# Hybrid attention, RWKV-7 and mixture-of-experts layer on one core: level tables loaded in the projection, the first block's keys before its decays, the merge's first loads in the mixer's last step

## The chip, the cores and the metric

The kernel is one program on one NeuronCore of a Trainium2 chip, written instruction by instruction for the five engines: TensorE (PE in the profile; PEld is its weight load), VectorE (DVE), ScalarE (ACT), GpSimd (POOL) and SyncE (SP), which only issues DMAs here. The metric is the device time of one execution in microseconds.

## The reference

```python
h  = concatenate([meta, x])                                   # 16 + 1024 tokens, D = 1024
cols = rmsnorm(h, norm_mix_g) @ w_in                           # q/k/v, RWKV columns, gates
att_out  = sliding_window_attention(q, k, v, sinks) @ w_o_attn  # window 128, 8 heads, 2 kv heads
rwkv_out = rwkv7_time_mix(...) @ w_o_rwkv                       # 8 heads of 64, state per head
#   w = -softplus(-(w0 + tanh(xw) @ w_decay_up)) - 0.5 ; decay = exp(-exp(w))
#   a = sigmoid(a0 + xa @ w_aaa_up)
#   kk = k * k_k ;  kk = kk / max(sqrt(sum(kk * kk)), 1e-12) ; k = k * (1 + (a - 1) * k_a)
#   S_t = S * decay + (S @ -kk) (kk * a)^T + v k^T ; y = S_t r
merged = sigmoid(gates[0]) * att_out + sigmoid(gates[1]) * rwkv_out
h = h + merged @ w_out
h = h + hierarchical_moe(rmsnorm(h, norm_ffn_g))                # top-1 group, top-2 of 8 experts
return rmsnorm(h, norm_final_g)[:, 16:]
```

## The kernel before

The program is a row of stages, each a block with one instruction stream per engine; the next stage begins when all streams of the last one are through. `norm_and_turn` normalises and transposes the tokens. `project` multiplies them with 36 column chunks of `w_in` (20 for the mixers, kept in the tile `cT`, and 16 for the gates, stored to memory as `gates`). `mix` runs both token mixers over nine blocks of 128 tokens. `merge` multiplies with the two output projections, eight column chunks of 128, and gates them. Then follow `route`, `experts` and `combine`. Matrix products are made in three passes of a high part and a remainder: ScalarE copies a tile to its high part (`wh`, `ah`), VectorE subtracts it (`wl`, `al`).

In `project`, SP loads the mixers' tables first (`load_mix_tables`, lines 268 to 277, counted on the semaphore `mix_par`), then the weights of chunk 2 and on (line 265), each when VectorE is through with the chunk two before. `wup`'s two loads stand behind chunk 19's weights. VectorE's loop does two chunks a turn: the weights' remainder of the chunk two ahead (line 400), then the token shift (lines 407 and 410). A chunk's weights have to be split before TensorE can begin it.

In `mix`, SP's stream begins with the loads of the level masks (`c_lev`, into the space of the attention logits `lg`) and of `id64` (lines 543 and 544), then the first bias. The masks say which entries a doubling step of the triangular inverse writes. All other engines first wait for `mix_par` to reach 17 loads (line 567 on ScalarE, after it three memsets of VectorE; 740, 965, 981). VectorE then scales the parameters (741, 742), converts the masks to bytes (744) and forms one more parameter (746); ScalarE waits for that last one (line 722). GpSimd fills the two identity tiles (`unit`, line 953).

Block 0 is prepared ahead of the loop: ScalarE's `stage_low` (tanh of the low-rank columns, 583), TensorE's `low_rank` (990) into banks 0 and 1, ScalarE's `low_rank` (tanh out of the banks, 611 and 614), VectorE's `decays` (754 to 759: scale, running sum, centring) and `keys` (767, 769), TensorE's `key_sums` (997, bank 0, after ScalarE has read that bank), VectorE's `key_norm` (774, 776), ScalarE's `key_norm` (root, 628), TensorE's `key_norms` (1003), VectorE's `factors` (780 to 789), `key_products` (793, 794) and `reads` (798, 799). ScalarE does `stage_v` (604, 605) and the four exponentials of `decays` (619 to 623) between its tanh and its root. `ar` and `bt` start TensorE's pair products of the block (1023). Each of the steps 0 to 7 of `body` also prepares the next block; step 8, the last, prepares none. Semaphores order all this, and each engine goes through its stream in the order written.

SP also writes zeros to `x_slots` and `y_rows` during the steps (lines 556 to 562), out of the padding columns of `cT`, and waits for all of them at its end. `sg` counts ScalarE's gate stage (589), `st` its attention stage, `va` its value stage; the last of each belongs to block 8 and is done in step 7.

In `merge`, SP's stream begins with the weights of chunk 0 (1244, 1245, tile `w_merge`) and two pairs of gates (1248; into the chunks `CH_K`, `CH_V` and `CH_WA`, `CH_G` of `cT`). Then, for each further chunk, it waits for the remainder of the chunk before and loads the next. ScalarE splits the weights (1291) and the mixers' results (1297), VectorE takes the remainders (1310, 1318), TensorE multiplies (1280), VectorE gates (1328, 1330).

Of the kernel before, what the change touches and what calls it, by code (L numbers as in the profile page):

```python
# [28 lines left out]
P = 128  # L29
# [238 lines left out]
def load_mix_tables(sp, t, d):  # L268

    for n in ("headones", "upper", "lower", "reset"):  # L270
        sp.dma_start(t[n], d["c_" + n]).then_inc(t["mix_par"], 16)
    sp.dma_start(t["gup"], d["w_gate_up"][0]).then_inc(t["mix_par"], 16)

    for at, n in ((0, "w0"), (1, "a0"), (2, "k_k"), (3, "k_a"), (5, "ln_x_g"), (6, "ln_x_b")):
        sp.dma_start(t["par"][:, at], d[n].rearrange("l (c p) -> p (l c)", p=P), allow_slow_non_contiguous=True).then_inc(t["mix_par"], 16)
    sp.dma_start(t["par"][:, 4], d["r_k"].rearrange("l (c a) k -> (a k) (l c)", a=2), allow_slow_non_contiguous=True).then_inc(t["mix_par"], 16)
    sp.dma_start(t["sink"], d["attn_sinks"][0:1, :].broadcast_to([P, HEADS])).then_inc(t["mix_par"], 16)


def project(nc, sems, t, d):  # L280
# [9 lines left out]
    with ExitStack() as ctx:  # L290
# [105 lines left out]
        def _(v):  # L396
# [23 lines left out]
            with v.Fori(0, MIXED) as i:  # L420
                for u in range(2):
                    low(2 * i + u + 2, u)
                    shift(2 * i + u, u)
            with v.Fori(MIXED, STEPS - 1) as i:
                for u in range(2):
                    low(2 * i + u + 2, u)


def mix(nc, sems, t, d):
# [18 lines left out]
    with ExitStack() as ctx:  # L448
# [3 lines left out]
            t[n] for n in ("headones", "upper", "lower", "reset", "wup", "gup", "par", "sink"))  # L452
        lev, id64 = sb("lev", [P, 2 * len(LEVELS) + 1, HD], U8), sb("id64", [P, HD])
        hw0, ha0, kkw, hka, rkw, lng, lnb, omk = (par[:, n] for n in range(8))
# [4 lines left out]
        lg = sb("lg", [P, HEADS, BAND])  # L459
        lev_in = lg[:, :, :].rearrange("p h k -> p (h k)")[:, 0:(2 * len(LEVELS) + 1) * HD].rearrange("p (l j) -> p l j", j=HD)  # L460
        st8 = sb("st8", [P, 7, HEADS])
# [80 lines left out]
        def _(sp):  # L542
            sp.dma_start(lev_in, d["c_lev"]).then_inc(t["mix_par"], 16)
            sp.dma_start(id64[:, :], d["c_id64"]).then_inc(t["mix_par"], 16)

# [15 lines left out]
            for k in range(SURE + 2 * (NBLK - 2), BLOCKS):  # L561
                sp.dma_start(yz[k], zeros).then_inc(t["x_zeroed"], 16)
            sp.wait_ge(t["x_zeroed"], 16 * ((ROOM + TOPK * SEQ) // P + BLOCKS - SURE))

        @block.scalar
        def _(act):
# [154 lines left out]
            link = Chain(act, s["a"], base)  # L721
            act.wait_ge(s["init"], 7)
            stage_low(0, first=True)
            low_rank(0)
            stage_v(0)
            decays(0)
            key_norm(0)
            base += link.n
# [7 lines left out]
        def _(v):  # L736
# [6 lines left out]
            v.wait_ge(s["init"], 5)  # L743
            v.tensor_copy(lev[:, :, :], lev_in).then_inc(s["init"], 1)
            v.wait_ge(s["init"], 6)
            v.tensor_scalar(omk, hka, -1.0, 1.0, ALU.mult, ALU.add).then_inc(s["init"], 1)
            v.wait_ge(s["init"], 7)
            v.sem_inc(s["fin"], 1)
# [21 lines left out]

            def key_norm(j):

                v.wait_ge(s["ss"], 2 * j + 1)
                v.tensor_scalar(kn8, bank[0][:, 0:HEADS], 1e-24, None, ALU.max).then_inc(s["rn"], 1)
                v.wait_ge(s["rn"], 3 * j + 1)
                v.reciprocal(kn8, kn8).then_inc(s["rn"], 1)
# [155 lines left out]

            link = Chain(v, s["v"])
            decays(0, link)
            keys(0, link)
            key_norm(0)
            factors(0, link)
# [42 lines left out]
        def _(pe):  # L980
# [12 lines left out]

            def key_sums(j):
                pe.wait_ge(s["kkr"], j + 1)
                for p in range(PAIRS):
                    last = pe.matmul(bank[0][:, 2 * p:2 * p + 2], kp[:, p], headones[:, 0:P:HD], start=True, stop=True)
                last.then_inc(s["ss"], 1)
# [207 lines left out]

            low_rank(0)
            pe.wait_ge(s["th"], 4)
            key_sums(0)
            key_norms(0)  # L1210
# [4 lines left out]


def merge(nc, sems, t, d):

    gl0, gl1, ah_done, al_done, gm, dn = sems(*(f"g_{k}" for k in "gl0 gl1 ah al gm dn".split()))

# [5 lines left out]
    with ExitStack() as ctx:  # L1226
# [8 lines left out]
        source = [CH_Q + k for k in range(K2)] + [CH_RR + k for k in range(K2)]  # L1235
        gates = d["gates"].rearrange("(b n p) j -> n p b j", p=P, b=2)
        woa = d["w_o_attn"].rearrange("l (c p) n -> p (l c) n", p=P)
        wor = d["w_o_rwkv"].rearrange("l (c p) n -> p (l c) n", p=P)
        block = ctx.enter_context(nc.Block())

        @block.sync
        def _(sp):
            def load_weights_out(j):
                sp.dma_start(w[:, 0:K2], woa[:, :, j * P:(j + 1) * P]).then_inc(ld, 16)
                sp.dma_start(w[:, K2:], wor[:, :, j * P:(j + 1) * P]).then_inc(ld, 16)

            def load_gates(j):
                sp.dma_start(tiles[j % 2], gates[j]).then_inc((gl0, gl1)[j % 2], 16)

            load_weights_out(0)  # L1250
            load_gates(0)
            load_gates(1)
            for j in range(1, KD):
                sp.wait_ge(wl_done, SPENT + j)
                load_weights_out(j)
                if j > 1:
                    sp.wait_ge(dn, 2 * (j - 1))
                    load_gates(j)
                if 3 <= j < 7:
# [25 lines left out]
        def _(act):  # L1285
            def high(j):
                act.wait_ge(ld, SPENT_LD + 32 * (j + 1))

                if j >= 2:
                    act.wait_ge(mm, SPENT + 2 * (j - 1))  # L1290
                act.activation(wh[:, j % 2], w[:, :, :], ACT.Copy).then_inc(wh_done, 1)

# [786 lines left out]
def program(nc, d):  # L2079
    with ExitStack() as ctx:  # L2080
# [13 lines left out]
        with nc.sbuf_tensor("cT", [P, CHUNKS, TP], F32) as cT:  # L2094
            t["cT"] = cT
            t["w_in_loaded"] = sems("w_in_0", "w_in_1")
            t["mix_par"], t["x_zeroed"] = sems("mix_par", "x_zeroed")
            with ExitStack() as mixers:

                for n, shape in (("headones", [P, P]), ("upper", [P, 2, P]), ("lower", [P, P]), ("reset", [P, PAIRS * P]),  # L2100
                                 ("wup", [P, 2, RD]), ("gup", [P, RD]), ("par", [P, 9, PAIRS]), ("sink", [P, HEADS])):
                    t[n] = mixers.enter_context(nc.sbuf_tensor(n, shape, F32))[:]
                with ExitStack() as inner:
                    for n, shape, dt in (("xh", [P, KD, TG], F32R), ("xl", [P, KD, TG], F32R), ("w_in_sb", [P, 2, KD, P], F32)):
                        t[n] = inner.enter_context(nc.sbuf_tensor(n, shape, dt))
# [45 lines left out]
```

## Time and profile before

| | us |
|---|---|
| median of 3 runs | 1660.4 (1656.0 to 1661.2) |
| the profiled execution's own time | 1664.63 |
| its span, first to last instruction | 1662.1 |
| TensorE matmuls busy | 1436.2 (86%) |
| VectorE busy | 758.5 (46%) |
| ScalarE busy | 601.5 (36%) |
| mean granted TensorE clock | 0.933 |

A row of the timeline is an instruction, or several alike in a row: its start in us from the span's start, its length, engine and line, what it writes and reads, and in brackets how long the engine had been idle and what released it. An issue of a DMA stands under SPq with the time that the issue took, not the transfer. A row of windows gives each engine's busy time in a stretch; its PEclk is the granted share of TensorE's full clock, 1.00 for 2.4 GHz and 0.50 for 1.2 GHz.

### The profile page before, as it was taken

The page shows a single profiled execution, that of the slowest core. Times are in us where ns is not written, and L with a number is a line of the kernel's source. Part 1 is how long each engine was busy: PE and PEld are TensorE (multiplying, and loading weights), DVE is VectorE, ACT ScalarE, POOL GpSimd, SP SyncE. Part 2 cuts the span into 40 slices and gives each one's busy share as a digit, 9 for nine tenths or more (in the row PEclk, how much of TensorE's full clock was granted, in tenths as well). Part 3 has the DMA queues.
Part 4 walks back from the last instruction along what each step waited for, and adds up shares of the span by engine and source line. Part 5 has one row for each costly group of instructions (what it writes and reads, how often), then busy time and mean ns, then how long its engine had stood idle before and what let it go on. Part 6 is the DMA issues. An engine that isn't in the chain of part 4 may idle for free. (4 is left out here: it accounts for less than half of the span.)

```text
span 1662.1 us, 30539 instructions
## 1 busy us (share of the span) xinstructions
PE 1436.2 (86%) x12046; PEld 1120.8 (67%) x12046; DVE 758.5 (46%) x1463; ACT 601.5 (36%) x1178; POOL 71.0 (4%) x94
## 2 busy tenths in 40 slices
PE   2799999999947888878888879989939999999956
PEld 2799999888836766666666657868834666655532
DVE  3423333101046666566666636445634444444435
ACT  6211111211124645655665453214412333333314
POOL 0000000000001001101100100000110000000011
PEclk9899999999968899999899799989969999999978
DMA  3211111233111453255147305524449999999946
GB/s 129 60 49 50 38 57 51 76 101 101 63 49 30 102 130 82 49 130 125 43 93 165 68 24 181 202 70 156 192 195 418 390 390 392 388 393 390 391 168 244
DMA packets 230988, 267.00 MB, mean 161 GB/s; under 512 B 147552, under 2 KB 193248, under 8 KB 217584
## 3 DMA queue, kind: packets, MB, share of 16 engines
q1 hardware_dynamic: 226288, 248.86, 44.4%
q0 software_dynamic: 4608, 16.78, 2.6%
q8 instruction: 74, 1.21, 0.3%
q14 instruction: 18, 0.15, 0.0%
HBM read 185.92 MB, written 79.69 MB: 160 GB/s over the span
## 5 line engine op out<-in xcount | busy, mean ns | idle before, releaser
L344 PE MATMUL proj_ps<-xh,wh 128*128 128x348 f32 (+1 forms) x736 | 255.7, 347 | 8.0 <-DVE wl L400 8.0
L344 PE MATMUL proj_ps<-xh,wl 128*128 128x348 f32 (+1 forms) x736 | 255.8, 348 | 0.0
L344 PE MATMUL proj_ps<-xl,wh 128*128 128x348 f32 (+1 forms) x736 | 255.7, 347 | 0.0
L1788 PE MATMUL hh_ps<-w_gu,xT 128*128 128x512 f32 x512 | 228.5, 600 | 3.2 <-DMA w_gu<-in_e_up 3.2
L400 DVE TENSOR_TENSOR wl<-w_in_sb,wh 128x1024 fp32r<-128x1024 f32 x36 | 44.0, 1226 | 292.5 <-ACT wh L362 292.5
L1788 PEld LDWEIGHTS hh_ps<-w_gu,xT 128*128 128x128 f32 x512 | 96.3, 193 | 112.9 <-issue 109.2
L344 PEld LDWEIGHTS proj_ps<-xh,wh 128*128 128x128 f32 x736 | 138.8, 189 | 19.5 <-DVE wl L400 8.4
L344 PEld LDWEIGHTS proj_ps<-xh,wl 128*128 128x128 f32 x736 | 138.9, 189 | 11.3
L344 PEld LDWEIGHTS proj_ps<-xl,wh 128*128 128x128 f32 x736 | 139.0, 189 | 10.8
L368 ACT ACTIVATE raw<-proj_ps 128x1044 f32<-128x1044 f32 x20 | 20.9, 1046 | 194.0 <-PE proj_ps L344 194.0
L1942 DVE TENSOR_TENSOR wd_low<-w_dn,wd_high 128x2048 fp32r<-128x2048 f32 x32 | 73.4, 2292 | 28.3 <-ACT wd_high L1862 28.3
L1935 DVE COPY y<-y_ps 128x512 f32<-128x512 f32 x64 | 41.3, 686 | 78.9 <-PE y_ps L1808 78.9
L1853 ACT ACTIVATE sg_e<-hh_ps 128x256 f32<-128x256 f32 x32 | 12.3, 384 | 155.7 <-PE hh_ps L1788 155.7
L373 ACT ACTIVATE raw<-proj_ps 128x1024 f32<-128x1024 f32 x16 | 16.4, 1027 | 136.5 <-PE proj_ps L344 136.5
L1862 ACT ACTIVATE wd_high<-w_dn 128x1024 fp32r<-128x1024 f32 x64 | 63.8, 1048 | 0.0
L1280 PE MATMUL mrg_ps<-ah,wh_m 128*128 128x512 f32 x128 | 50.6, 395 | 10.1 <-DVE al L1318 10.1
L1806 PE MATMUL y_ps<-wd_high,hT 128*128 128x512 f32 x128 | 54.1, 423 | 4.7 <-DVE wd_low L1942 4.7
L1925 DVE SCALAR_TENSOR_TENSOR sg_e<-sg_e,hh_ps 128x256 f32<-128x256 f32 x32 | 13.5, 421 | 85.7 <-ACT sg_e L1853 85.6
L1780 PEld LDWEIGHTS x_ps<-ident,xr 128*128 128x128 f32 x256 | 34.0, 192 | 26.8 <-issue 14.9
L1808 PE MATMUL y_ps<-wd_high,hT_low 128*128 128x512 f32 x128 | 51.5, 402 | 0.0
L1807 PE MATMUL y_ps<-wd_low,hT 128*128 128x512 f32 x128 | 51.0, 399 | 0.0
L1280 PE MATMUL mrg_ps<-ah,wl_m 128*128 128x512 f32 x128 | 50.3, 393 | 0.0
(334 smaller groups left out, 2597.7 us busy)
## 6 DMA issues: line engine op xcount, KB each, us to landing
w_gu<-in_e_gate SPq DMA_DIRECT2D x32, 1024.0 KB, 7.3
w_gu<-in_e_up SPq DMA_DIRECT2D x32, 1024.0 KB, 9.8
w_dn<-in_e_down SPq DMA_DIRECT2D x32, 1024.0 KB, 12.1
x_slots<-cT SPq DMA_DIRECT2D x48, 512.0 KB, 7.0
w_in_sb<-in_w_in SPq DMA_DIRECT2D x36, 512.0 KB, 4.0
xr<-x_slots SPq DMA_DIRECT2D x32, 512.0 KB, 13.2
y_rows<-y SPq DMA_DIRECT2D x32, 512.0 KB, 12.6
bias<-in_c_bias SPq DMA_DIRECT2D x8, 1088.0 KB, 5.9
```

The lines of the kernel that those rows point to most:

```text
L344: last = pe.matmul(ps[:, u, g, 0:width], a[:, u, k], b[:, k, at:at + width], start=(k == 0 and a is wh and b is xh), stop=(k == KD - 1 and ...
L368: act.activation(raw[:, u, 1:1 + TG].rearrange("p (g j) -> p g j", g=NGROUPS), ps[:, u, :, 0:GROUP], ACT.Copy).then_inc(ev, 1)
L400: v.tensor_tensor(wl[:, u], w[:, u], wh[:, u].bitcast(F32), ALU.subtract).then_inc(wl_done, 1)
L1280: last = pe.matmul(ps[:, b], x[:, j % 2, k], y[:, k, rows], start=(k == b * K2 and x is wh and y is ah), stop=(k == (b + 1) * K2 - 1 and y ...
L1780: last = pe.transpose(ps_x[:, k], xr[u][:, k:D:KD], ident[:, :])
L1788: last = pe.matmul(ps_h[:, u % 2].rearrange("p a f -> p (a f)"), xT[:, u % 2, k], w[:, u, :, k], start=(k == 0), stop=(k == KD - 1))
L1806: pe.matmul(ps_y[:, c], hT[:, u % 2, k], wdh[:, u % 2, k, c], start=(k == 0), stop=False)
L1807: pe.matmul(ps_y[:, c], hT[:, u % 2, k], wdl[:, u % 2, k, c], start=False, stop=False)
L1808: last = pe.matmul(ps_y[:, c], hTl[:, u % 2, k], wdh[:, u % 2, k, c], start=False, stop=(k == FK - 1))
L1862: act.activation(wdh[:, u % 2, k], wd[:, u, k], ACT.Copy).then_inc(wd_high, 1)
L1935: v.tensor_copy(y[:, u % 2, c], ps_y[:, c]).then_inc(ye, 1)
L1942: v.tensor_tensor(wdl[:, u % 2], wd[:, u], wdh[:, u % 2].bitcast(F32), ALU.subtract).then_inc(wd_low, 1)
```

## The change

Three things are moved. First, `c_lev` and `id64` are loaded with the other tables of the mixers in the projection, into tiles of their own, and VectorE converts the masks there, between its two loops; `mix_par` still counts 17 loads. The conversion goes from the mixer's start, and the counts of `init` with it.

Second, for block 0 alone, VectorE does `keys` and `key_norm` ahead of `decays`, TensorE puts the key sums into bank 2 and ahead of its wait for ScalarE's reading of bank 0, and ScalarE does its root ahead of `stage_v` and the exponentials.

Third, SP loads the merge's first weights (into the chunk `CH_G` of `cT`) and its first pair of gates at the end of its stream in `mix`, after the zero writes, when `sg`, `st` and `va` say that block 8's columns have been read. The merge's SP then loads chunk 1's weights at once, and the second pair of gates when the remainder of chunk 0 is done, since that pair overwrites `CH_G`.

```diff
@@ load_mix_tables
+    sp.dma_start(t["lev_in"][:, :, :], d["c_lev"]).then_inc(t["mix_par"], 16)
+    sp.dma_start(t["id64"], d["c_id64"]).then_inc(t["mix_par"], 16)
@@ project, VectorE
                     low(2 * i + u + 2, u)
                     shift(2 * i + u, u)
+            v.wait_ge(t["mix_par"], 16 * MIX_LOADS)
+            v.tensor_copy(t["lev"][:, :, :], t["lev_in"][:, :, :])
             with v.Fori(MIXED, STEPS - 1) as i:
@@ mix, SP
-            sp.dma_start(lev_in, d["c_lev"]).then_inc(t["mix_par"], 16)
-            sp.dma_start(id64[:, :], d["c_id64"]).then_inc(t["mix_par"], 16)
...
             sp.wait_ge(t["x_zeroed"], 16 * ((ROOM + TOPK * SEQ) // P + BLOCKS - SURE))
+            sp.wait_ge(s["sg"], NBLK - 1)
+            load_w_merge(sp, t, d, cT[:, CH_G, 0:SEQ].rearrange("p (c j) -> p c j", j=P), 0)
+            sp.wait_ge(s["st"], 5 * (NBLK - 1))
+            sp.wait_ge(s["va"], 2 * NBLK)
+            load_gate_pair(sp, t, d, cT[:, CH_K:CH_K + 2, 0:SEQ], 0, t["gates_loaded"])
@@ mix, ScalarE
-            act.wait_ge(s["init"], 7)
+            act.wait_ge(s["init"], 6)
             stage_low(0, first=True)
             low_rank(0)
+            key_norm(0)
             stage_v(0)
             decays(0)
-            key_norm(0)
@@ mix, VectorE
-            v.tensor_copy(lev[:, :, :], lev_in).then_inc(s["init"], 1)
+            v.tensor_scalar(omk, hka, -1.0, 1.0, ALU.mult, ALU.add).then_inc(s["init"], 1)
             v.wait_ge(s["init"], 6)
-            v.tensor_scalar(omk, hka, -1.0, 1.0, ALU.mult, ALU.add).then_inc(s["init"], 1)
-            v.wait_ge(s["init"], 7)
...
-                v.tensor_scalar(kn8, bank[0][:, 0:HEADS], 1e-24, None, ALU.max).then_inc(s["rn"], 1)
+                v.tensor_scalar(kn8, bank[n][:, 0:HEADS], 1e-24, None, ALU.max).then_inc(s["rn"], 1)
...
-            decays(0, link)
             keys(0, link)
-            key_norm(0)
+            key_norm(0, 2)
+            decays(0, link)
             factors(0, link)
@@ mix, TensorE
             low_rank(0)
+            key_sums(0, 2)
             pe.wait_ge(s["th"], 4)
-            key_sums(0)
             key_norms(0)
@@ new helpers
+def load_w_merge(sp, t, d, w, j):
+    for n, first in (("w_o_attn", 0), ("w_o_rwkv", RD // P)):
+        wo = d[n].rearrange("l (c p) n -> p (l c) n", p=P)
+        sp.dma_start(w[:, first:first + RD // P], wo[:, :, j * P:(j + 1) * P]).then_inc(t["w_in_loaded"][0], 16)
+def load_gate_pair(sp, t, d, tile, j, loaded):
+    sp.dma_start(tile, d["gates"].rearrange("(b n p) j -> n p b j", p=P, b=2)[j]).then_inc(loaded, 16)
@@ merge, SP
-            load_weights_out(0)
-            load_gates(0)
-            load_gates(1)
-            for j in range(1, KD):
+            sp.wait_ge(ld, SPENT_LD + 32)
+            load_w_merge(sp, t, d, w, 1)
+            sp.wait_ge(wl_done, SPENT + 1)
+            load_gate_pair(sp, t, d, tiles[1], 1, gl1)
+            for j in range(2, KD):
                 sp.wait_ge(wl_done, SPENT + j)
...
@@ merge, ScalarE and VectorE: chunk 0 is read from CH_G
-                act.activation(wh[:, j % 2], w[:, :, :], ACT.Copy).then_inc(wh_done, 1)
+                act.activation(wh[:, j % 2], w[:, :, :] if j else first, ACT.Copy).then_inc(wh_done, 1)
-                v.tensor_tensor(wl[:, j % 2], w[:, :, :], wh[:, j % 2].bitcast(F32), ALU.subtract).then_inc(wl_done, 1)
+                v.tensor_tensor(wl[:, j % 2], w[:, :, :] if j else first, wh[:, j % 2].bitcast(F32), ALU.subtract).then_inc(wl_done, 1)
```

## Rows read from the trace of the kernel before

**Rows 1.** Timeline, mixer's start; columns: start, length (us), engine, line, operation, [idle, releaser].

```profile
467.19 0.27 DVE L739 MEMSET S_m<- 128x256 f32 x1
...
469.50 0.93 ACT L572 ACTIVATE kb<-cT 64x16 f32<-64x16 f32 x4 [6.30 <-DMA id<-in_c_id]
...
469.54 0.61 POOL L953 COPY T_m<-id 128x512 f32<-128x512 f32 x1 [469.12 <-DMA id<-in_c_id]
469.59 0.58 DVE L742 TENSOR_SCALAR par<-par 128x4 f32<-128x4 f32 x1
...
470.20 0.88 DVE L744 CAST lev<-lg 128x704 uint8<-128x704 f32 x1
...
471.41 0.31 ACT L583 ACTIVATE lora<-cT 64x128 f32<-64x128 f32 x1 [0.68 <-DVE par L746]
...
472.19 2.08 PE L990 MATMUL mix_ps<-lora,wup 64*128 64x128 f32 x16 [2.29 <-ACT lora L584]
...
475.29 1.16 ACT L614 ACTIVATE tha<-mix_ps,par 128x128 f32<-128x128 f32 x4
475.45 0.43 DVE L754 TENSOR_SCALAR lw<-th 128x512 f32<-128x512 f32 x1 [4.16 <-ACT th L611]
...
478.81 0.21 ACT L619 ACTIVATE el<-cs 128x4 f32<-128x4 f32 x1 [1.64 <-DVE lw L759]
...
480.43 1.84 PE L997 MATMUL mix_ps<-headones,kp 128*128 128x2 f32 x8 [6.16 <-DVE kp L769]
480.59 1.28 ACT L628 ACT_TABLE_LOAD   x1
...
482.75 0.63 ACT L628 ACTIVATE kp<-st 128x512 f32<-128x512 f32 x1 [0.87 <-DVE st L776]
...
484.58 0.69 DVE L780 TENSOR_TENSOR kk<-kk,mix_ps 128x512 f32<-128x512 f32 x1 [1.87 <-PE mix_ps L1003]
...
488.12 0.69 DVE L793 TENSOR_TENSOR bt<-th,em 128x512 f32<-128x512 f32 x1
...
490.67 0.80 PE L1023 MATMUL mix_ps<-ar,bt 64*128 64x256 f32 x2 [6.13 <-DVE ar L799]
```

**Rows 2.** Timeline, mixer's step 0: a table load and ScalarE's tanh behind it.

```profile
496.10 1.28 ACT L583 ACT_TABLE_LOAD   x1
...
497.39 0.31 ACT L583 ACTIVATE lora<-cT 64x128 f32<-64x128 f32 x1
```

**Rows 3.** Windows, key sums and steps 3 and 7: busy (x instructions), clock, DMA.

```profile
480.00:483.00 3.00, 1.84 (x8) 1.78 (x8) 0.66 (x3) 2.11 (x4) 0.00 (x0) 0.50 0.00 0
652.70:710.50 57.80, 47.07 (x869) 37.59 (x869) 37.26 (x81) 33.79 (x81) 4.82 (x7) 0.94 0.40 93
885.10:946.20 61.10, 52.03 (x869) 41.77 (x869) 37.30 (x81) 33.77 (x81) 4.82 (x7) 0.86 0.66 155
```

**Rows 4.** Timeline, step 7's last zero writes and last gate operation.

```profile
918.75 5.77 SPq L562 DMA_DIRECT2D y_rows<-cT  x2
...
946.00 0.31 ACT L589 ACTIVATE sg<-sg 128x128 f32<-128x128 f32 x1
```

**Rows 5.** Timeline, start of the merge.

```profile
992.19 0.41 SPq L1244 DMA_DIRECT2D w_merge<-in_w_o_attn  x1
...
996.40 1.06 ACT L1291 ACTIVATE wh_m<-w_merge 128x1024 fp32r<-128x1024 f32 x1 [6.94 <-DMA w_merge<-in_w_o_rwkv]
...
999.46 0.77 PE L1280 MATMUL mrg_ps<-ah,wh_m 128*128 128x512 f32 x1 [10.14 <-DVE al L1318]
```

**Rows 6.** Timeline, start of the stage behind the merge.

```profile
1090.47 0.37 SPq L1378 DMA_DIRECT2D w_router<-in_w_grp  x1
...
1090.65 2.00 ACT L1409 ACTIVATE msh<-cT 128x1024 fp32r<-128x1024 f32 x2 [19.33 <-ACTq L1403]
```

**Rows 7.** Timeline, start of the projection: chunk 2's weights, issue and first use.

```profile
58.91 1.24 SPq L265 DMA_DIRECT2D w_in_sb<-in_w_in  x2
...
67.57 1.05 ACT L362 ACTIVATE wh<-w_in_sb 128x1024 fp32r<-128x1024 f32 x1
```

More of the change, by code:

```diff
@@ L452, in mix @@
             t[n] for n in ("headones", "upper", "lower", "reset", "wup", "gup", "par", "sink"))
-        lev, id64 = sb("lev", [P, 2 * len(LEVELS) + 1, HD], U8), sb("id64", [P, HD])
+        lev, id64 = t["lev"], t["id64"]
         hw0, ha0, kkw, hka, rkw, lng, lnb, omk = (par[:, n] for n in range(8))
@@ L459, in mix @@
         lg = sb("lg", [P, HEADS, BAND])
-        lev_in = lg[:, :, :].rearrange("p h k -> p (h k)")[:, 0:(2 * len(LEVELS) + 1) * HD].rearrange("p (l j) -> p l j", j=HD)
         st8 = sb("st8", [P, 7, HEADS])
@@ L769, in keys, with key_norm @@
                 v.tensor_tensor(kp[:, :, :], kk[:, :, :], kk[:, :, :], ALU.mult).then_inc(s["kkr"], 1)
-            def key_norm(j):
+            def key_norm(j, n=0):
                 v.wait_ge(s["ss"], 2 * j + 1)
-                v.tensor_scalar(kn8, bank[0][:, 0:HEADS], 1e-24, None, ALU.max).then_inc(s["rn"], 1)
+                v.tensor_scalar(kn8, bank[n][:, 0:HEADS], 1e-24, None, ALU.max).then_inc(s["rn"], 1)
                 v.wait_ge(s["rn"], 3 * j + 1)
@@ L933, in _ @@
             link = Chain(v, s["v"])
+            keys(0, link)
+            key_norm(0, 2)
             decays(0, link)
-            keys(0, link)
-            key_norm(0)
             factors(0, link)
@@ L992, in low_rank, with key_sums @@
                             last.then_inc(s["mmw"], 1)
-            def key_sums(j):
+            def key_sums(j, n=0):
                 pe.wait_ge(s["kkr"], j + 1)
                 for p in range(PAIRS):
-                    last = pe.matmul(bank[0][:, 2 * p:2 * p + 2], kp[:, p], headones[:, 0:P:HD], start=True, stop=True)
+                    last = pe.matmul(bank[n][:, 2 * p:2 * p + 2], kp[:, p], headones[:, 0:P:HD], start=True, stop=True)
                 last.then_inc(s["ss"], 1)
@@ L1214, in _ @@
             body(NBLK - 1, last_block=True)
+def load_w_merge(sp, t, d, w, j):
[4 more added lines that the diff above has]
+    sp.dma_start(tile, d["gates"].rearrange("(b n p) j -> n p b j", p=P, b=2)[j]).then_inc(loaded, 16)
 def merge(nc, sems, t, d):
-    gl0, gl1, ah_done, al_done, gm, dn = sems(*(f"g_{k}" for k in "gl0 gl1 ah al gm dn".split()))
+    gl0 = t["gates_loaded"]
+    gl1, ah_done, al_done, gm, dn = sems(*(f"g_{k}" for k in "gl1 ah al gm dn".split()))
     ld, wh_done, wl_done, mm = t["w_in_loaded"][0], t["w_high"], t["w_low"], t["chunk_done"]
@@ L1235, in merge @@
         source = [CH_Q + k for k in range(K2)] + [CH_RR + k for k in range(K2)]
-        gates = d["gates"].rearrange("(b n p) j -> n p b j", p=P, b=2)
-        woa = d["w_o_attn"].rearrange("l (c p) n -> p (l c) n", p=P)
-        wor = d["w_o_rwkv"].rearrange("l (c p) n -> p (l c) n", p=P)
+        first = cT[:, CH_G, 0:SEQ].rearrange("p (c j) -> p c j", j=P)
         block = ctx.enter_context(nc.Block())
@@ L1242, in _ @@
         def _(sp):
[L1243 to L1248, printed above, removed]
-            load_weights_out(0)
-            load_gates(0)
-            load_gates(1)
-            for j in range(1, KD):
+            sp.wait_ge(ld, SPENT_LD + 32)
[3 more added lines that the diff above has]
+            for j in range(2, KD):
                 sp.wait_ge(wl_done, SPENT + j)
[L1255 to L1258, printed above, removed]
+                load_w_merge(sp, t, d, w, j)
+                sp.wait_ge(dn, 2 * (j - 1))
+                load_gate_pair(sp, t, d, tiles[j % 2], j, (gl0, gl1)[j % 2])
                 if 3 <= j < 7:
@@ L2096, in program @@
             t["w_in_loaded"] = sems("w_in_0", "w_in_1")
-            t["mix_par"], t["x_zeroed"] = sems("mix_par", "x_zeroed")
+            t["mix_par"], t["x_zeroed"], t["gates_loaded"] = sems("mix_par", "x_zeroed", "gates_loaded")
             with ExitStack() as mixers:
                 for n, shape in (("headones", [P, P]), ("upper", [P, 2, P]), ("lower", [P, P]), ("reset", [P, PAIRS * P]),
-                                 ("wup", [P, 2, RD]), ("gup", [P, RD]), ("par", [P, 9, PAIRS]), ("sink", [P, HEADS])):
+                                 ("wup", [P, 2, RD]), ("gup", [P, RD]), ("par", [P, 9, PAIRS]), ("sink", [P, HEADS]), ("id64", [P, HD])):
                     t[n] = mixers.enter_context(nc.sbuf_tensor(n, shape, F32))[:]
+                t["lev"] = mixers.enter_context(nc.sbuf_tensor("lev", [P, 2 * len(LEVELS) + 1, HD], U8))
                 with ExitStack() as inner:
-                    for n, shape, dt in (("xh", [P, KD, TG], F32R), ("xl", [P, KD, TG], F32R), ("w_in_sb", [P, 2, KD, P], F32)):
+                    for n, shape, dt in (("lev_in", [P, 2 * len(LEVELS) + 1, HD], F32), ("xh", [P, KD, TG], F32R), ("xl", [P, KD, TG], F32R), ("w_in_sb", [P, 2, KD, P], F32)):
                         t[n] = inner.enter_context(nc.sbuf_tensor(n, shape, dt))
```

## The prediction, made before the changed kernel was run

> **What bounds the kernel now.** I read the timeline of the two places that the change touches, since the page's chain of work only reaches the last stage. In each row the bracket names what ended the idle time. At the mixer's start [rows 1] the reader is to see that four engines begin together at 469.50 to 469.59, released by the landing of the identity table `id64`, while VectorE had its memsets done by 467.46: a transfer ends last. From there to the first pair products (490.67) one chain runs through all engines, each idle while the next works: ScalarE's tanh, TensorE's low-rank products, VectorE's decays, then its keys, TensorE's key sums, ScalarE's root, TensorE's key norms, VectorE's factors. Nothing in it waits for a transfer after 469.6. Steps 1 to 8 of the mixer repeat such a chain (two middle ones stand in [rows 3]). The merge's start is read last [rows 5]: the first weights are issued at 992.19, ScalarE splits them at 996.40, TensorE starts at 999.46; again a transfer ends last. So the change touches two stretches in which the whole core waits for one thing, and time taken out there moves everything behind it forward.
>
> **Part 1, the tables.** Removed from the mixer's start: two DMA issues, their landing, and the 0.88 us conversion of the level masks [rows 1]. What is late next? ScalarE needs the third memset (467.19+0.27 = 467.46). It then does the four `kb` copies and the `vtok` copy, which took from 469.50 to 470.73 (the tanh's row says that 0.68 us of idleness began then), 1.23 us. The parameter operations on VectorE, 0.17 to 0.58 each, three of them, end by about 468.5 without the conversion, so they are no longer last. The tanh starts at 467.50+1.23+0.02 = 468.75, not 471.41: **2.66 us** saved.
>
> One cost is not in the trace. GpSimd's two `unit` copies (0.61 each) now start with the block, beside the memsets. Where they run beside VectorE now, an operation of 128x4 took 0.58 and ended with the first copy [rows 1]. Bounds: nothing, or both copies, 1.22 us lost; a gain is excluded, since the memsets already run alone. I take nothing, because the row that was held back is a tensor_scalar and not a memset. The Trainium skill (SBUF — State Buffer, Who interferes with whom) says that a VectorE instruction with at most one SBUF input outside the two-port modes does not contend with GpSimd: by it the loss is nothing, by the row alone up to 1.22; no run here shows a memset beside a copy.
>
> In the projection the two issues stand ahead of chunk 2's weights on SP's queue: about 1.0 us more than 58.91, while ScalarE first reads those weights at 67.57 [rows 7]. A load of 512 KB would have to take over 7 us to be late, and TensorE would still have chunk 1 to do. The conversion goes into VectorE's stream behind chunk 19's shift, with a wait for all 17 table loads. Queued behind that wait are the remaining weight remainders, and TensorE behind those. But the last two table loads are issued ahead of chunk 20's weights on the same queue, and VectorE has already used chunk 20's and 21's weights there. Cost zero; without that cover it would be 0.88 once.
>
> **Part 2, keys ahead of decays.** Nothing is computed less; the order changes, and the key sums go to bank 2, so they need not wait until ScalarE has read bank 0. From the tanh at 468.75, all by [rows 1] shifted by 2.66: low-rank products 469.53 to 471.61; key sums right behind them (1.84, since the keys, started by 468.5, need some 1.6, from about 478.8 to 480.43) to 473.45; VectorE's clamp and reciprocal 0.44 (482.27 to 482.71), so 473.89. Its decays, 475.45 to 478.81 (ScalarE's release), 3.36 us, now run to 477.25. Meanwhile ScalarE ends `tha` at 473.79, loads the root's table (1.28) to 475.07, and root plus transposes take 1.87 (482.71 to 484.58), to 476.94: 0.31 before VectorE wants them. Factors to pair products take 490.67-484.58 = 6.09, giving **483.34**. Against 490.67 that is 7.33, of which 2.66 belong to part 1 and **4.67** to the order.
>
> The cover to watch is ScalarE: the root now stands between tanh and exponentials, so a second table load is needed. `stage_v` (476.45 to 477.17, 0.72) follows the root (0.63), at 475.70, to 476.42; table load to 477.70; the four exponentials 1.78 (478.81 to 480.59), to 479.48. Their reader, the product `bt`, comes 3.54 (484.58 to 488.12) after the factors' start, at 480.79. Slack 1.31. In return the tanh that now loads its table at 496.10 needs none; but it lies beside TensorE's work, so nothing is gained. These TensorE prices are those of a granted clock of 0.50, the lower level of 1.2 GHz, as around the key sums [rows 3]; should they already run at 2.4 GHz, at most half of 1.84, 0.9 us, would come on top. I take nothing.
>
> What a switch costs: the load's row is 1.28, and the tanh behind it starts 1.29 after the load did [rows 2]. The Trainium skill (ScalarE: Activation LUTs, What ACT_TABLE_LOAD costs) adds a drain and states about 2.66 us per switch, and asks to batch functions by set, which this order breaks. By the page the exponentials would end near 482.24 and the factors be held too, some 1.5 us lost; here the row shows no drain.
>
> **Part 3, the merge's first data.** The loads move behind the zero writes, the last of which is issued by 924.5, and behind `sg`, whose last step ends at 946.31 [rows 4]. Then they have 45 us until the merge, where they took some 4.2. ScalarE no longer waits: at the next stage's start, where nothing is loaded first, it began 0.18 after SP's first issue (1090.47 to 1090.65) [rows 6]. So its split starts at 992.37, not 996.40: **4.03 us**. Remainders, activations' splits and TensorE hang on it in the same order, so TensorE starts at 995.43, with the lower clock as before. The second gate pair now waits for the first remainders (about 994.7, not 993.2); its reader comes only after chunk 0's work and chunk 1's first half, over 10 us later. Chunk 1's weights are issued earlier. Cost: zero, and late gates would cost what they are late. The moved transfers, 1.5 MB in the last step, could slow it. Bounds: nothing, as step 3 [rows 3], with zero writes in it, is no longer than its like; or one step's difference, 3.3 (below). I take nothing.
>
> **Sum.** 2.66+4.67+4.03 = 11.36. The profiled execution took 1664.63 (span 1662.1 and 2.5 around it), so it becomes 1653.3. It stands 4.2 above the median of the runs, 1660.4; from that I forecast **1649.0**.
>
> **Rivals.**
> (a) The table switch is longer than its row. Two loads of twice 1.28: key norms at 478.22, exponentials at 482.05, `bt` 1.3 late: 1650.3. Against it: [rows 2]. The page of the Trainium skill named above has the same mechanism. Chance 0.05.
> (b) One of the two starts keeps its length: the merge's ScalarE is held by something else (1653.0), or the first step's order is given back, VectorE's queue simply being the longest (1653.7). For it: slack is only 0.31 at the key norms. Against: each price is a whole idle stretch. Chance 0.12.
> (c) The clock. Steps with the same work took 57.8 at a granted clock of 0.94 and 61.1 at 0.86 [rows 3], so a step can cost 3.3 more by where it stays at 1.2 GHz, and a shift of 7 us may move that. Two steps more like the long one: 11.36-6.6, 1655.6. Chance 0.07. The long one like the short one: 1645.7. Chance 0.08.
> (d) Slower: the same mechanism in all six other middle steps, +19.8-11.4 = +8.4, 1668.8. It decides from the fourth on (13.2 against 11.36). For it: the long step exists, and it comes last. Against: the five not shown are within 1 us of the short one. Chance 0.04.
> (e) The change doesn't do what it says: a wait among the moved ones (VectorE's for the tables, SP's for `sg`) is late and holds its queue, and what was saved is waited for elsewhere, 1660. Chance 0.02.
>
> **How the numbers follow.** The forecast has 0.62. The range: downwards the better clock, 3.3, and about one more for the spread of the runs (1656.0 to 1661.2); upwards 1.2 for GpSimd, 1.3 for the switch and 4.0 for one start not gained, 6.5 together: 1644.5 to 1656. About 0.3%, 5 us, is what a measurement of this kernel can tell from no change. Faster by that means under 1655.4: forecast, (a), (b) and the good half of (c), 0.87, less some for noise: 0.85. Within it: the bad half of (c), (e) and noise, 0.10. Slower: (d) and a little, 0.05.
>
> **What would show it.** Right: no engine waits for a DMA at the mixer's start; first tanh about 1.6 after the start of the state's memset; the pair products about 16.1 after it (23.5 now); two table loads before the exponentials and none before the next tanh; the merge's ScalarE about 0.2 after SP, TensorE 3.1 later. Wrong: `bt` waiting for exponentials, the factors for key norms, the state's memset longer than 0.27, or middle steps over 59 at a clock below 0.90.

## The result, and the profile after

| | before | after |
|---|---|---|
| first comparison, median of 4 executions each | 1659.27 (1656.0 to 1661.2) | 1645.95 (1645.65 to 1647.84) |
| its profiled execution (span) | 1664.63 (1662.1) | 1646.13 (1643.7) |
| all executions of the kernel, median | 1658.6 (74, 1651.5 to 1666.4) | 1647.8 (22, 1641.5 to 1658.3) |
| mean granted TensorE clock of the profiled execution | 0.933 | 0.940 |

The ratio of the first comparison is 0.9917, with a 95% interval of 0.9897 to 0.9937: 13.3 us by the medians, where 11.4 were forecast. Two more sets of the same kernel gave 0.9938 (0.9914 to 0.9962) and 0.9935 (0.9914 to 0.9956); the medians over all executions lie 10.8 us apart.

The mixer's start, in the timeline of the changed kernel (columns as in [rows 1], whose lines these answer to):

```profile
466.14 0.61 POOL L957 COPY T_m<-id 128x512 f32<-128x512 f32 x1 [465.73 <-POOLq L292]
...
466.30 0.51 DVE L743 MEMSET kb<- 128x544 f32 x1 [23.35 <-PEq L292]
466.70 0.60 POOL L957 COPY TT_m<-id 128x512 f32<-128x512 f32 x1
...
466.96 0.27 DVE L745 MEMSET S_m<- 128x256 f32 x1
467.15 0.19 DVE L747 TENSOR_SCALAR par<-par 128x8 f32<-128x8 f32 x1
...
467.32 0.93 ACT L578 ACTIVATE kb<-cT 64x16 f32<-64x16 f32 x4 [4.33 <-DVE S_m L745]
467.44 0.17 DVE L750 TENSOR_SCALAR par<-par 128x4 f32<-128x4 f32 x1
...
468.56 0.31 ACT L589 ACTIVATE lora<-cT 64x128 f32<-64x128 f32 x1
...
471.36 1.86 PE L1001 MATMUL mix_ps<-headones,kp 128*128 128x2 f32 x8
...
473.26 0.17 DVE L778 TENSOR_SCALAR st<-mix_ps 128x8 f32<-128x8 f32 x1 [3.90 <-PE mix_ps L1001]
...
473.62 1.28 ACT L634 ACT_TABLE_LOAD   x1
...
474.92 0.63 ACT L634 ACTIVATE kp<-st 128x512 f32<-128x512 f32 x1
...
475.69 1.09 PE L1007 MATMUL mix_ps<-ident,kp 128*128 128x128 f32 x4 [2.46 <-ACT kp L634]
...
476.28 1.28 ACT L625 ACT_TABLE_LOAD   x1
476.81 0.69 DVE L784 TENSOR_TENSOR kk<-kk,mix_ps 128x512 f32<-128x512 f32 x1
...
478.73 0.61 ACT L629 ACTIVATE cs<-tmp 128x512 f32<-128x512 f32 x1
...
480.35 0.69 DVE L797 TENSOR_TENSOR bt<-th,em 128x512 f32<-128x512 f32 x1
...
482.90 1.22 PE L1027 MATMUL mix_ps<-ar,bt 64*128 64x256 f32 x4 [6.13 <-DVE ar L803]
```

GpSimd, TensorE, VectorE and SP start at 466.1 to 466.3, and no releaser is a transfer any more. ScalarE is released by the state's memset, and its tanh starts at 468.56, 1.60 after that memset began (4.22 in [rows 1]). The key sums follow at 471.36, the root at 474.92 between two table loads, and the first pair products at 482.90, 15.94 after the memset, where [rows 1] have 23.48.

The next tanh, which needed a table load in [rows 2], in the same timeline:

```profile
488.32 0.30 ACT L589 ACTIVATE lora<-cT 64x128 f32<-64x128 f32 x1
```

It has none ahead of it. Windows of the steps 4, 7 and 8, the last (columns as in [rows 3], which have steps 3 and 7):

```profile
702.50:760.60 58.10, 47.07 (x869) 37.70 (x869) 37.26 (x81) 33.83 (x81) 4.82 (x7) 0.94 0.40 94
877.40:935.00 57.60, 48.78 (x869) 39.36 (x869) 37.32 (x81) 33.68 (x81) 4.83 (x7) 0.91 0.70 164
935.00:980.20 45.20, 36.62 (x809) 29.92 (x809) 22.62 (x45) 22.82 (x54) 0.00 (x0) 1.00 0.12 37
```

Step 7 took 57.60 us where it took 61.10, with the same 869 products. The last step, with the moved transfers in it, took 45.20; before, it was 45.08.

The moved loads on SP in the last step, and the merge's start (timeline; these answer to [rows 4] and [rows 5]):

```profile
935.19 0.43 SPq L1225 DMA_DIRECT2D cT<-in_w_o_attn  x1
...
936.26 0.45 SPq L1230 DMA_DIRECT2D cT<-gates  x1
```

```profile
981.14 0.37 SPq L1225 DMA_DIRECT2D w_merge<-in_w_o_attn  x1
981.16 1.06 ACT L1299 ACTIVATE wh_m<-cT 128x1024 fp32r<-128x1024 f32 x1 [2.77 <-PEq L452]
...
984.23 0.77 PE L1288 MATMUL mrg_ps<-ah,wh_m 128*128 128x512 f32 x1 [5.97 <-DVE al L1326]
```

ScalarE starts 0.02 after SP's first issue, TensorE 3.09 after it; in [rows 5] these are 4.21 and 7.27. The start of the projection, with two more issues ahead of chunk 2's weights, answers to [rows 7]:

```profile
59.87 1.60 SPq L265 DMA_DIRECT2D w_in_sb<-in_w_in  x2
...
67.35 1.05 ACT L364 ACTIVATE wh<-w_in_sb 128x1024 fp32r<-128x1024 f32 x1
```

The weights are issued 0.96 later and read 0.22 earlier than there, and TensorE, busy without a gap from 53.29 to 461.87, needs 408.57 us for the projection (408.92 before): the two issues and the conversion cost nothing that these traces show.

The two spans lie 18.4 us apart. By the boundaries of the stages, the mixer's start gave 7.5 of it, step 7 3.5, the merge's start 4.2, and the stages from the routing on 3.6 (1090.47 to the end before, 1075.66 to the end after); the rest lost some 0.4. Neither step 7 nor those last stages were edited; the experiments tell which part belongs to the change.

### The profile page after: what moved, and what is told of

It reads as the page before. It is cut to its first block and busy times, and to the rows that moved or that the text cites. A ratio compares the mean times of both kernels' runs of the same rounds, so it can differ in the third digit from the quotient of the medians.

```text
span 1643.7 us, 30540 instructions
## 1 busy us (share of the span) xinstructions
PE 1436.5 (87%) x12046; PEld 1123.5 (68%) x12046; DVE 757.3 (46%) x1463; ACT 601.2 (37%) x1178; POOL 71.0 (4%) x94
## 5 line engine op out<-in xcount | busy, mean ns | idle before, releaser
L346 PEld LDWEIGHTS proj_ps<-xl,wh 128*128 128x128 f32 x736 | 138.9, 189 | 10.8
## 6 DMA issues: line engine op xcount, KB each, us to landing
xr<-x_slots SPq DMA_DIRECT2D x32, 512.0 KB, 13.3
```

The lines of the kernel that those rows point to most:

```text
L346: last = pe.matmul(ps[:, u, g, 0:width], a[:, u, k], b[:, k, at:at + width], start=(k == 0 and a is wh and b is xh), stop=(k == KD - 1 and ...
```

## The experiments

Local figures of each profiled execution: pair products from the start of the state's memset, ScalarE and TensorE from SP's first issue in the merge, the longest of steps 2 to 7; then the median of all executions and the ratio to the kernel before in the same rounds.

| kernel | pair products | ScalarE, TensorE | longest step | median | ratio (95%) |
|---|---|---|---|---|---|
| before | +23.48 | +4.21, +7.27 | 7: 61.08 | 1659.27 | |
| after | +15.94 | +0.02, +3.09 | 2: 58.95 | 1645.95 | 0.9917 (0.9897 to 0.9937) |
| part 1 alone | +20.87 | +3.80, +6.86 | 5: 58.38 | 1656.9 | 0.9993 (0.9980 to 1.0007) |
| part 2 alone | +18.41 | +4.70, +7.76 | 7: 61.08 | 1655.7 | 0.9986 (0.9970 to 1.0003) |
| part 3 alone | +23.35 | +0.02, +3.08 | 5: 58.69 | 1654.3 | 0.9976 (0.9963 to 0.9988) |
| before again | +23.41 | +3.62, +6.68 | 3: 61.08 | 1658.9 | 1.0002 (0.9986 to 1.0018) |
| after again | +15.96 | +0.03, +3.09 | 2: 61.25 | 1648.0 | 0.9938 (0.9914 to 0.9962) |
| root late | +21.00 | +0.02, +3.09 | 2: 58.30 | 1651.4 | 0.9964 (0.9949 to 0.9980) |
| two more switches | +18.06 | +0.03, +3.09 | 3: 60.98 | 1649.1 | 0.9943 (0.9923 to 0.9964) |
| stores not awaited | +15.95 | +0.02, +3.08 | 2: 61.20 | 1645.2 | 0.9920 (0.9901 to 0.9939) |
| after, third time | +15.94 | +0.02, +3.08 | 4: 60.67 | 1648.0 | 0.9935 (0.9914 to 0.9956) |
| parts 1 and 2 | +15.95 | +3.71, +6.77 | 3: 58.35 | 1652.9 | 0.9956 (0.9934 to 0.9979) |
| stores, again | +15.95 | +0.03, +3.09 | 2: 61.18 | 1645.9 | 0.9909 (0.9884 to 0.9935) |

### The parts alone

Part 1 alone: the kernel before, with the tables loaded and converted in the projection (of its edit, SP's lines).

```diff
@@ load_mix_tables
+    sp.dma_start(t["lev_in"][:, :, :], d["c_lev"]).then_inc(t["mix_par"], 16)
+    sp.dma_start(t["id64"], d["c_id64"]).then_inc(t["mix_par"], 16)
@@ mix, SP
-            sp.dma_start(lev_in, d["c_lev"]).then_inc(t["mix_par"], 16)
-            sp.dma_start(id64[:, :], d["c_id64"]).then_inc(t["mix_par"], 16)
```

> Only the tables move into the projection; keys, root and the merge stay as before. Theory (each waiting stretch is its own saving, and they add): the first tanh starts about 1.6 us after the state's memset and the pair products about 20.8 after it (23.5 before), about 2.7 us less in all. Rival (GpSimd's identity copies hold back VectorE's memsets): up to 1.2 us of it is lost and the state's memset takes longer than 0.27. Rival (given back later): pair products 2.7 earlier, but the time within 1 us of before. For the clock: step 7 of the mixer takes about 61 us if its length belongs to the program, 57 to 59 if it moves with small shifts.

State's memset and pair products in its timeline:

```profile
468.36 0.27 DVE L740 MEMSET S_m<- 128x256 f32 x1
...
489.23 1.22 PE L1022 MATMUL mix_ps<-ar,bt 64*128 64x256 f32 x4 [6.13 <-DVE ar L798]
```

489.23 less 468.36 is 20.87: 2.61 less than 23.48, for a forecast of 2.66.

Part 2 alone: the first block's order on three engines, nothing else (of its edit, VectorE's lines).

```diff
+            keys(0, link)
+            key_norm(0, 2)
             decays(0, link)
-            keys(0, link)
-            key_norm(0)
```

> Only block 0's order changes (keys, key sums in bank 2, key norm and root ahead of decays); the tables are still loaded at the mixer's start. Theory: pair products about 18.8 us after the state's memset (23.5 before), 4.7 us less. Rival (two table loads cost more than their rows): the product bt waits for the exponentials and the saving is 3.4 or less. Rival (given back later): the time within 1 us of before.

The same two rows:

```profile
468.22 0.27 DVE L739 MEMSET S_m<- 128x256 f32 x1
...
486.63 1.23 PE L1023 MATMUL mix_ps<-ar,bt 64*128 64x256 f32 x4 [6.12 <-DVE ar L799]
```

18.41, which is 5.07 less than before; on top of part 1 (20.87 to 15.94) it is 4.93. The forecast had 4.67.

Part 3 alone: the merge's first weights and gates loaded in the mixer's last step (of its edit, the first lines in `mix`).

```diff
+            sp.wait_ge(s["sg"], NBLK - 1)
+            load_w_merge(sp, t, d, cT[:, CH_G, 0:SEQ].rearrange("p (c j) -> p c j", j=P), 0)
```

> Only the merge's first weights and gates are fetched in the mixer's last step. Theory: the merge's ScalarE starts at most 0.2 us after SP's first issue there, TensorE 3.1 later (7.3 after SP before), 4.0 us less; the last step stays at 45.1 us. Rival (the transfers disturb the last step): the last step takes up to 3.3 longer and the saving is under 1.

Here ScalarE and TensorE start the merge 0.02 and 3.08 after SP. In the five traces with the old loads TensorE starts 6.68 to 7.76 after it, 7.07 in the mean; so the part is worth 4.0 (4.03 forecast). The last step took 45.09: the transfers don't slow it.

The kernel before, unchanged, beside these three:

> The kernel before once more, unchanged: a second trace and a comparison of a kernel with itself. Theory (the clock's place in a step varies by chance): step 7 takes between 57.5 and 61.1 us here, the later stages differ from the first trace by up to 3 us, ratio 1.000 with an interval of some 0.003 about it. Rival (the long step 7 belongs to this program and the change shortens it): step 7 takes 60.5 to 61.5 again.

Against the executions of the kernel before in the same rounds it gives 1.0002. Its trace has its long step at 3 instead of 7, with the same 61.08, and its stages from the routing on took 566.4 us instead of 571.6. The intervals of two single parts include no change although their saving is in the trace: 2.6 or 5 us is less than a program's own spread from execution to execution, 1651.5 to 1666.4. (Part 2's 5.07 would be a ratio of 0.9969, just below its interval; part 1's 2.61, 0.9984, lies inside.) The three ratios add up to some 7.5 us only (1.2, 2.3 and 4.0 of 1659), and so parts 1 and 2 were run together (their edits are those above), and the changed kernel twice more, unchanged.

> Parts 1 and 2 together, without part 3. By their rows 2.66 and 4.67, so the pair products stand 15.9 us after the state's memset as in the changed kernel, the merge's start keeps its 3.6 to 4.7 us between SP's first issue and ScalarE, and the time is 7.3 us under the kernel before, near 1651. By the ratios of the two single runs (0.9993 and 0.9986) it is 3.5 under it, near 1655: that would say that a part of what is saved at the mixer's start is waited for again behind it.

Pair products at +15.95 and 0.9956, which is 7.3 us of 1660.5: what the rows say (7.33) rather than the 3.5 of the single ratios, though the interval, 3.5 to 11.0 us, just reaches those. The traces don't show either that what is saved at the start is waited for again: from the pair products to step 2 it took 103.4 to 107.0 us in the three traces with the old start (both of the kernel before, and part 3 alone), and 101.6 to 105.8 in the six with the whole new one ("parts 1 and 2", the three of the changed kernel, and the two with the stores not awaited).

> The changed kernel once more, unchanged. Theory 1 (the three parts are worth what their rows say, 11.4 us, and the rest of the measured 13.3 is the luck of four executions with the clock): the median of the new executions lies some 11.4 us under the kernel before of the same rounds, about 1647.3 where that has 1658.7, and an execution with one long step of 61 us can occur here too. Theory 2 (the parts are worth less together, as the three runs of single parts add up to, 7.6 us): about 1651. Theory 3 (the shift itself has freed the mixer of its long step, 3.3 us more): under 1645.5, with no middle step over 60 us in this execution either. In all of them the local figures must be those of the first trace: pair products 15.9 us after the state's memset, merge's TensorE 3.1 after SP's first issue.

> The changed kernel for a third set of executions, beside the next two on the same chip. Ten executions so far lie between 1643.1 and 1652.2 with a median of 1646.05; the spread goes with the mean granted clock (0.942 at 1643.08, 0.933 at 1652.2). Theory 1 (the three parts are worth 11.4 us, the rest is the clock's chance): 10 to 13 us under the kernel before of the same rounds. Theory 2 (7.6, the sum of the three single runs' ratios): 7 to 9 under it.

10.4 and 12.5 us by the medians. The 13.3 of the first comparison lies above what the 22 executions show together (10.8), and the 7.5 came of three ratios that are each uncertain by 2 to 3 us either way.

### The long step

Windows of "after again": its step 2 (61.2 us), step 3, and the eight microseconds in which step 2 fell behind:

```profile
585.30:646.50 61.20, 51.48 (x869) 41.51 (x869) 37.28 (x80) 33.68 (x81) 4.83 (x7) 0.86 0.37 89
646.50:704.20 57.70, 47.09 (x869) 37.68 (x869) 37.27 (x81) 33.84 (x81) 4.82 (x7) 0.94 0.40 93
617.30:625.30 8.00, 8.00 (x72) 7.13 (x71) 1.22 (x4) 4.25 (x9) 0.75 (x2) 0.51 0.00 0
```

The same part of step 4 in the first trace of the changed kernel:

```profile
734.50:742.50 8.00, 8.00 (x119) 7.18 (x118) 2.98 (x10) 5.39 (x11) 1.16 (x2) 0.79 0.00 0
```

The step has the same 869 products; it falls behind where TensorE is busy without a gap and is granted 0.51 of its clock, nearly all of that at the lower level of 1.2 GHz, instead of 0.79. Among the steps 2 to 7, one over 60 us occurs in eight of the thirteen traces: at 2 three times, at 3 twice, at 4 once and at 7 twice, in the kernel before as in the changed one, and not in every execution of the changed one. So neither kernel owns it.

The widest spread lies ahead of these steps, from the first pair products, in step 0, to the start of step 2. Windows of "after again" and of "before again":

```profile
483.68:585.30 101.62, 83.24 (x1442) 66.74 (x1442) 64.19 (x137) 50.52 (x121) 10.25 (x14) 0.86 0.24 57
490.43:597.43 107.00, 89.87 (x1442) 72.84 (x1442) 64.31 (x136) 51.85 (x122) 10.26 (x14) 0.80 0.23 54
```

The same 1442 products took 5.4 us more at the lower granted clock. In the other trace of the kernel before it was 103.4, in the other two of the changed kernel 103.6 and 105.8: the two kernels overlap here too.

Over the 22 executions of the changed kernel the time goes with the mean granted clock (correlation -0.83): 1641.54 at 0.942, 1653.11 at 0.930. The Trainium skill (TensorE: Matmul & The Clock Gate, What's actually happening) says that the chip's look at TensorE's activity runs free and doesn't start anew with a kernel; a long step that wanders agrees with that, but no run here shows that it is the cause, and it stays open what decides the place.

### What holds part 2 up

ScalarE's order put back, VectorE's and TensorE's new order kept:

```diff
             low_rank(0)
-            key_norm(0)
             stage_v(0)
             decays(0)
+            key_norm(0)
```

> The changed kernel, but ScalarE keeps the old order in the first block: value stage and exponentials, and then the root. VectorE and TensorE keep the new order. Theory 1 (part 2 is worth its price only because ScalarE's root moves too): the exponentials wait for the decays, which now come after the key norm, so they run from about 476.9 to 478.7 us; table load 1.28 and root 0.63 end near 480.6, key norms 1.1 later, and the factors start some 5.0 us later than the 476.81 of the changed kernel. Pair products about 21 us after the state's memset (15.9 in the changed kernel, 20.9 where only part 1 is made): the whole of part 2 is lost, some 5 us. Rival (VectorE's order alone carries the gain, the root being hidden by VectorE's own queue): pair products within 1 us of 15.9.

Timeline: the last exponential, table load, root, factors.

```profile
479.08 0.61 ACT L629 ACTIVATE cs<-tmp 128x512 f32<-128x512 f32 x1
479.72 1.28 ACT L634 ACT_TABLE_LOAD   x1
481.01 0.63 ACT L634 ACTIVATE kp<-st 128x512 f32<-128x512 f32 x1
...
482.91 0.69 DVE L784 TENSOR_TENSOR kk<-kk,mix_ps 128x512 f32<-128x512 f32 x1 [5.01 <-PE mix_ps L1007]
```

The factors wait 5.01 us for the key norms, the pair products come at +21.00, and the time is 3.4 us above that of the changed kernel in the same rounds (by the rows 5.1). The whole of part 2 hangs on the root's place, as expected.

Two table loads more, behind the root:

```diff
             key_norm(0)
+            act.activation(scr[:, 0:1], sink[:, 0:1], ACT.Exp)
+            act.activation(scr[:, 1:2], headones[:, 0:1], ACT.Sqrt)
             stage_v(0)
```

> The changed kernel, with two operations of one column added to ScalarE's stream in the first block, right behind the root: an exponential and a square root on numbers that nobody uses. Each needs its function table, so two table loads more stand ahead of the real exponentials. By the rows (1.28 each, the tiny operations some 0.1 to 0.2 each) the exponentials come 2.8 to 3.0 us later; the one that the product bt reads ended at 478.82, 1.53 ahead of bt at 480.35, so bt comes 1.3 to 1.5 us later and the pair products stand 17.2 to 17.4 us after the state's memset. By a price of 2.66 per switch (the Trainium skill, ScalarE: Activation LUTs, What ACT_TABLE_LOAD costs) the exponentials come 5.5 later, bt 4.0 later, and the pair products stand near 19.9. Were ScalarE not near the path at all, 15.9.

Timeline: the added operations with the second load between them, the last exponential, `bt` and the pair products.

```profile
477.84 0.20 ACT L733 ACTIVATE scr<-sink 128x1 f32<-128x1 f32 x1
478.05 1.28 ACT L734 ACT_TABLE_LOAD   x1
...
479.34 0.20 ACT L734 ACTIVATE scr<-headones 128x1 f32<-128x1 f32 x1
...
482.73 0.61 ACT L630 ACTIVATE cs<-tmp 128x512 f32<-128x512 f32 x1
483.44 0.69 DVE L800 TENSOR_TENSOR bt<-th,em 128x512 f32<-128x512 f32 x1 [2.15 <-ACT cs L630]
...
486.00 1.22 PE L1030 MATMUL mix_ps<-ar,bt 64*128 64x256 f32 x4 [8.24 <-DVE ar L806]
```

An operation ends at 478.04, the load starts at 478.05 and the next operation at 479.34: 1.28 and nothing beside it. The exponentials came 3.0 later, counted from the memset (10.62 to 13.64), two loads and two operations of 0.20 with their starts. `bt` came 2.11 later and waited 2.15 for the last exponential, so the pair products stand at +18.06: between the two figures expected, and nearer the rows'. The miss of some 0.7 is in my slack: I had counted from the exponential that `bt` reads (`em`), while `bt` waits for the count of all four, whose last ends 1.01 before `bt` in the changed kernel. 3.02 less 1.01, and 0.1 for the signal, is 2.11. The Trainium skill (ScalarE: Activation LUTs, What ACT_TABLE_LOAD costs) states 2.66 per switch; an estimate by it was 19.9. The measured 1.28 and +18.06 decide here.

### One step further: the last stores not awaited

The projection's end doesn't wait for its last two stores. Their source lies in the space of `mats`, which VectorE first fills behind the pair products; VectorE waits for the stores there, behind `reads`, and SP ahead of the load of the gates. Of the edit, the waits are shown; the shared space is left out.

```diff
-            sp.wait_ge(gs0, 16 * (GATES // 2))
-            sp.wait_ge(gs1, 16 * (GATES // 2))
...
+            for k in range(2):
+                v.wait_ge(t["gates_stored"][k], 16 * (GATES // 2))
```

> The changed kernel, and beyond it: the projection's stream on SP no longer waits at its end for the last two stores of the gates. Their source, and some other early tiles, lie in the space of the mixer's later matrices, which VectorE fills only behind the first pair products, and VectorE waits there; SP waits for the stores before it loads the gates back. In the trace of the changed kernel TensorE's last product of the projection ends near 461.9, the last store is issued at 463.01 (0.33), and the next stage begins at 466.11. Theory 1 (the landing of that store is what the stage waits for): the mixer begins 2.5 to 2.8 us sooner, near 463.4, all behind it as well, so the time is 1643.3 where the changed kernel has 1646. Rival (the start of the stage costs that long whatever is waited for, or the first block then waits for something else such as the store at VectorE's new wait): the pair products come at the same distance from the projection's last product as before, no gain.

> The kernel that doesn't wait for the last two gate stores, again, beside the changed kernel on the same chip. In its first trace the mixer's first instruction came 1.77 us after ScalarE's last one of the projection had begun, where the changed kernel has 4.15: 2.38 us. Theory 1 (all behind it moves forward): 2.4 us under the changed kernel's median of the same rounds, some 1643.7 beside 1646. Rival (what is saved there is waited for again in the mixer): no difference.

Timelines of the changed kernel and of this one: ScalarE's last operation of the projection, the last store's issue, the mixer's first issue.

```profile
461.96 1.03 ACT L375 ACTIVATE raw<-proj_ps 128x1024 f32<-128x1024 f32 x1 [10.06 <-PE proj_ps L346]
463.01 0.33 SPq L325 DMA_DIRECT2D gates<-raw  x1
466.11 0.35 SPq L551 DMA_DIRECT2D bias<-in_c_bias  x1
```

```profile
462.66 1.02 ACT L375 ACTIVATE room<-proj_ps 128x1024 f32<-128x1024 f32 x1 [10.06 <-PE proj_ps L346]
463.71 0.33 SPq L327 DMA_DIRECT2D gates<-room  x1
464.43 0.35 SPq L551 DMA_DIRECT2D bias<-in_c_bias  x1
```

From ScalarE's operation to the mixer's start 4.15 became 1.77, 2.38 us, and the pair products keep their distance of 15.95 from the memset. The store itself landed 2.63 us after its issue in the changed kernel, at 465.64, and the mixer began 0.47 later. By the medians it is 2.8 and 2.1 us faster than the changed kernel in the same rounds (1645.16 and 1645.89 beside 1647.98 both times). The ratios' intervals overlap, so the times alone would not show it; the traces do.

## Why the prediction was right, and where not

**Part 1** (2.66): 2.61 in the trace of part 1 alone. What came next was the memset, as said. The cost left at nothing, GpSimd's copies beside the memsets, is nothing: two of these took 0.51 and 0.27 us beside the copies, and they took the same in the kernel before, where nothing ran beside them. That agrees with the rule of the Trainium skill named there (SBUF — State Buffer, Who interferes with whom). The tensor_scalar at 467.15, beside the second copy, took 0.19 (0.17 in the kernel before) and delayed nobody.

**Part 2** (4.67): 5.07 alone, 4.93 on top of part 1. The chain came as worked out, the key norms ending at 476.78. The slack of 0.31 at the key norms was near nothing: they ended at 476.78 and the factors began at 476.81. VectorE had come there about 0.2 sooner than forecast, counted from the memset, which is most of the 0.26 that part 2 gave beyond its term on top of part 1. The key sums took 1.86 (1.84 forecast), so the clock gave nothing there. The slack of 1.31 at `bt` was 1.01. (The "steps 1 to 8" that repeat the chain are blocks 1 to 8; they are prepared in the steps 0 to 7.)

**Part 3** (4.03): 4.0. That it fits so closely is partly luck: ScalarE began 0.02 after SP and not 0.18, which gives 4.2 against the trace that the prediction was read from, while the old start was 0.2 shorter in the mean of five traces. Of the bounds for the last step, 0 to 3.3, it was 0.

**Sum** (11.36): 11.5 in the traces, 10.8 by the medians of all executions; 1649.0 was forecast, and the 22 executions have 1647.8. The forecast started from the median of three executions, 1660.4; from the 1658.6 of all 74 the same sum gives 1647.2.

**Rivals.** (a) falls with the row of the load: 1.28, no drain. (b) falls with the merge's and the first step's starts in every trace; but its warning, that the order may be given back by a queue, is what "root late" shows when ScalarE's part is undone. (e) falls too, as both starts gave their shares (+15.94 and +3.09). (d), all middle steps long, occurred in no trace.

**The step that failed** is (c), the clock. I took the long step for a property of its place ("it comes last") that a shift of the program may move or remove, and gave both outcomes a chance. In the first comparison step 7 was indeed short, which would have read as the gain of (c), 1645.7 forecast and 1645.95 measured. The second trace of the kernel before has the long step at 3, and that of the changed one at 2, 61.25 at a clock of 0.86, which the prediction had named as a sign that it was wrong; it is none, as the long step belongs to the single execution. The right term was a spread of several us either way on any one execution, of both kernels, and not an effect of the change. The profiled execution of before stood 4.2 above the median, and a long step doesn't explain that, as most executions that were profiled have one; what sets it apart are its stages from the routing on, 571.6 us, where the first trace of the changed kernel has 568.0 and the eleven others have 566.0 to 566.7. Why these stages took longer there stays open.

## What to carry to other kernels

Where a whole core waits at a stage's start, name the event that ends last, then the one that would be next, and price the distance between them: that gave three sums within 0.4 us of what the traces of the parts show. An order that is changed on one engine may need its counterpart on another; without ScalarE's root moved, VectorE's new order was worth nothing (+21.00 beside +20.87). And a difference of two single traces is no verdict on stages that were not edited: some 7 of the 18.4 us between these two spans lay in step 7 and in the stages from the routing on, and further traces of the same two kernels did not repeat either difference (58.5 and 58.3 us for step 7, 566.4 and 566.1 for the last stages).

## What the runs showed of the hardware

- Steps of the same 869 products took 56.9 to 61.25 us, at a granted clock of 0.86 to 0.89 in those over 60 and 0.88 to 0.94 in the others, and a step of 61 us turned up at different places of the same program.
- The conversion of the masks took 0.88 us beside GpSimd's copy and 0.52 in the projection without one; a tensor_scalar of 128x4 took 0.58 beside the first copy and 0.17 behind both. Memsets ran beside the same copies at their usual length (0.51, 0.17 and 0.27).
- A switch of ScalarE's table cost 1.28 us each of the four times that it stands in the first block of "two more switches", and the operation behind it started 1.29 or 1.30 after the load did.
- The wait for the last store at the end of a stage cost 2.4 us: from the store's issue to the next stage's first instruction it was 3.10 with the wait and 0.72 without. The store, of 512 KB, landed 2.63 us after its issue.
